# The first marks of a gate table compare an fp32 ruler instead of an fp16 copy of it

## The diff under test

The comparison of G_A reads the constant tile itself, in fp32, instead of the fp16 copy G_IOTA. The output stays fp16, and the two values of each partition that the instruction takes (the key and the gate's part) stay fp32. The copy is still made, and G_B's comparison still reads it. The numbers 0..127 are the same in both types.

```diff
                         for t in range(GC):
                             for l in range(2):
-                                ins = v.tensor_scalar(G_A[:, b, t, l, :], G_IOTA, E_T[:, 0, ds(n * GC + t, 1)],
+                                ins = v.tensor_scalar(G_A[:, b, t, l, :], cst("iota"), E_T[:, 0, ds(n * GC + t, 1)],
                                                       G_PARTS[:, l, ds(n * GC + t, 1)], ALU.is_equal, ALU.mult)
```

## The computation

```python
cand_i = i_top[:, :, 0, :, None] * PEER_N_KEYS + i_top[:, :, 1, None, :]
best_s, best_pos = lax.top_k(cand_s, PEER_TOPK)
experts = jnp.take_along_axis(cand_i, best_pos, axis=-1)
g = jax.nn.softmax(best_s, axis=-1)
act = jax.nn.gelu(jnp.einsum('thkd,td->thk', expert_u[experts], xb))
wgt = g * act
return jnp.einsum('thk,thkd->td', wgt, expert_v[experts])
```

## Baseline

| | |
|---|---|
| median of 3 runs | 3155.89 us (3154.53 to 3173.46) |
| profiled execution | 3161.19 us, its span 3159.1 us |
| busy in the span | PE 96%, PEld 62%, DVE 59%, ACT 29%, POOL 47% |
| the marks of G_A (L2237) | from 1997.4 to 2425.4 us, 1024 instructions, 362.2 us busy |
| their share of the chain that ended last | 6% of the span |

### Profiler output for the unedited kernel

How to read it: one execution, slowest core, us unless ns; L and a number is a source line. 1 busy time by engine, 2 the same in 40 slices (tenths; PEclk the granted TensorE clock), 3 DMA queues, 4 the chain that set the end, 5 groups by cost and what they waited for, 6 DMA issues and landing times.

```text
span 3159.1 us, 41049 instructions
## 1 busy us (share of the span) xinstructions
PE 3035.3 (96%) x15372; PEld 1964.9 (62%) x15516; DVE 1873.9 (59%) x3819; ACT 931.1 (29%) x1464; POOL 1477.4 (47%) x788
## 2 busy tenths in 40 slices
PE   8999998999999999998999999999999999999998
PEld 6888786687667877886777444444444444444444
DVE  6433597647554342016522999799997366555664
ACT  2001225523641011024223232433333322222222
POOL 4664469856025664567456433433332344433342
PEclk9998998999999999999999999999999999999999
DMA  4222122123332232222133444445555755566551
GB/s 144 107 80 99 65 105 53 44 75 103 128 127 107 98 110 89 85 107 74 55 110 130 160 159 151 158 197 199 199 199 199 263 197 192 198 213 212 200 193 59
DMA packets 139832, 429.99 MB, mean 136 GB/s; under 512 B 8641, under 2 KB 79425, under 8 KB 116545
## 3 DMA queue, kind: packets, MB, share of 16 engines
q1 hardware_dynamic: 125216, 353.40, 31.4%
q10 hardware_dynamic: 7200, 68.68, 5.2%
q0 software_dynamic: 7296, 6.31, 0.9%
HBM read 358.10 MB, written 73.40 MB: 137 GB/s over the span
## 4 chain that ended last, share of the span: by engine, by line
PE 75%; DVE 16%; issue 6%; ACT 1%; DMA 1%; DVEq 1%; SPq 0%; POOL 0%; ACTq 0%; POOLq 0%
PE bank L1093 11%; PE bank L1094 11%; PE bank L1095 11%; DVE work L2237 6%; PE bank L659 4%; PE bank L655 4%; PE bank L654 4%; PE bank L687 3%; PE bank L682 3%; PE bank L683 3%; PE bank L913 3%; PE bank L908 3%; PE bank L909 3%; PE bank L783 2%; DVE hF L1739 1%
## 5 line engine op out<-in xcount | busy, mean ns | idle before, releaser
L2428 POOL TENSOR_TENSOR work<-ring,work 128x4096 bf16<-128x4096 f32 x64 | 509.7, 7964 | 891.9 <-ACT work L1539 891.9
L1093 PE MATMUL bank<-work 128*128 128x512 bf16 x2005 | 763.0, 381 | 5.7 <-DVE work L2266 2.7
L1094 PE MATMUL bank<-work 128*128 128x512 bf16 x2005 | 763.5, 381 | 3.2 <-ACT work L1550 1.0
L1095 PE MATMUL bank<-work 128*128 128x512 bf16 x1990 | 757.7, 381 | 2.2
L2452 POOL CAST w_parts<-ring 128x1024 fp32r<-128x1024 f32 (+3 forms) x212 | 232.0, 1095 | 654.8 <-DMA ring<-in_wstream 158.5
L2454 POOL TENSOR_TENSOR w_parts<-ring,w_parts 128x1024 fp32r<-128x1024 f32 (+3 forms) x212 | 515.1, 2430 | 17.0
L2266 DVE TENSOR_TENSOR work<-hF,work 128x512 bf16<-128x512 f32 x128 | 307.8, 2405 | 252.7 <-ACT work L1624 249.6
L2237 DVE TENSOR_SCALAR work<-work 128x128 f16<-128x128 f16 x1024 | 362.2, 427 | 0.0
L1095 PEld LDWEIGHTS bank<-work 128*128 128x128 bf16 x2048 | 200.8, 98 | 243.3 <-issue 2.8
L1093 PEld LDWEIGHTS bank<-work 128*128 128x128 bf16 x2048 | 200.9, 98 | 239.6 <-issue 6.2
L1094 PEld LDWEIGHTS bank<-work 128*128 128x128 bf16 x2048 | 200.7, 98 | 235.5 <-issue 3.0
(11 more groups left out here) (346 smaller groups left out, 4869.0 us busy)
## 6 DMA issues: line engine op xcount, KB each, us to landing
ring<-in_wstream SPq DMA_DIRECT2D x128, 2048.0 KB, 7.7
hidden<-hF ACTq DMA_DIRECT2D x32, 1024.0 KB, 3.9
gates<-work ACTq DMA_DIRECT2D x16, 2048.0 KB, 8.2
hF<-hidden SPq DMA_DIRECT2D x32, 1024.0 KB, 6.7
work<-gates SPq DMA_DIRECT2D x32, 1024.0 KB, 10.1
rpb_tiles<-in_rpb POOLq DMA_DIRECT2D x192, 16.0 KB, 2.4
work<-rpb_tiles POOLq DMA_DIRECT2D x24, 128.0 KB, 4.8
ring<-in_wstream SPq DMA_DIRECT2D x5, 512.0 KB, 3.9
```

Of the source, the lines that this page charges most:

```text
L1093: pe.matmul(out, a(0), b(0), start=(start and k == 0), stop=False)
L1094: pe.matmul(out, a(0), b(1), start=False, stop=False)
L1095: mm = pe.matmul(out, a(1), b(0), start=False, stop=(stop and k == n - 1))
L2428: nc.gpsimd.tensor_tensor(SPLIT[:, p, 1, :], ring[:, p, :], SPLIT[:, p, 0, :], ALU.subtract).then_inc(lo, 1)
```

## Timing with the edit

Change in run time: +1.3%.

The changed kernel takes 3200.1 us (median of 4 runs, 3190.04 to 3211.03) against 3155.21 us for the kernel before (4 runs): a ratio of 1.0134, 95% interval 1.0086 to 1.0182. Over more runs the medians are 3191.21 us (6 runs) and 3157.53 us (17 runs), a ratio of 1.0102, 1.0067 to 1.0138.

The account below looks back on a forecast made before the run. The prediction took VectorE to bound the sixteen slots of marks, with TensorE already waiting. 1024 marks at 0.032 us more each sum to 33 us, for a forecast of 3189 us, from 3167 to 3203.

Parts of the forecast that it names:

- VectorE bounds the stage: In the sixteen slots of marks: VectorE is busy all 26.35 us of a slot, while TensorE has 24.31 us of work.
- The fp32 form waits for GpSimd just as long: Batch of marks beside GpSimd's 7.97 us subtraction: fp32 was expected to wait as fp16 does, 7.7 us.
- strongest way to the other side: Marks' stage: fp32 comparison runs one column a cycle without waiting for GpSimd; slot 25.5 us, kernel near 3142 us.
- The price of a mark: Each of 1024 marks: 0.15 + 2 x 0.05 = 0.25 us in fp32 against 0.225 us, taken as 0.032 us more.
- the allowance of 7 ns: In a mark's price: rounding of small numbers, taken as worth a few ns more, giving 0.032 us a mark.
- TensorE stands 4 us a slot: In the slots of marks: TensorE's wait grows from 2.0 to 4 us a slot with the fp32 ruler.
- No later stage gives it back: After the marks: later stages are bound by TensorE, so none recovers the time lost in the slots.
- The sum: Whole kernel: 1024 marks x 0.032 us = 33 us more, all on the path.
- the two outcomes that the prediction held likeliest: Whole kernel: slower by over 1%, chance 0.56, and within 1%, chance 0.40.

## Review

### Why the prediction was right

**The cause of the outcome.** The 1024 marks, VectorE instructions that compare a ruler of 128 columns with a key, take 0.033 us more each when the ruler is fp32: 362.2 us busy became 396.2 us, and the stage that they fill grew from 428.2 to 462.3 us. With an fp32 copy of the ruler in the tile of the fp16 one the stage was as long (463.0 us). With marks of 64 columns instead of 128, which leaves out half of the keys, the fp32 kernel was back at the time of the kernel before (3155.88 us, ratio 0.9994, 0.9969 to 1.0020; the stage 428.6 us), so the columns are the whole of it: 64 of them cost 16 ns from fp16 and 33 ns from fp32. The Trainium skill, VectorE: DVE Perf Modes, the perf-mode tier table, has tensor_scalar twice as fast in bf16 as in fp32, at four elements a cycle against two. These runs, with fp16 in place of bf16, agree on the ratio of two, and show that an fp32 source with an fp16 output goes at the slower rate.

**VectorE bounds the stage: right.** The prediction read from one slot of 26.35 us that VectorE never paused and that TensorE had 24.31 us of work. With 28.52 us a slot VectorE still never paused, and the 34.1 us of the stage are 2.1 us for each of its 16 slots. The proof is a pair of runs in which GpSimd's subtraction covered half of its columns and took 4.1 us: VectorE's work with the fp16 ruler fell to 22.6 us, the slot stopped at TensorE's 24.3 us, and the same fp32 ruler then cost 6.6 us of stage in place of 34.1.

**The fp32 form waits for GpSimd just as long: right.** The batch beside GpSimd's 7.96 us instruction took 7.8 us more than a quiet batch, as with fp16 (7.7 us), and 3.8 us more when that instruction took 4.1 us. The prediction's strongest way to the other side was that the fp32 comparison falls to the rate of G_B's (2.27 us for 2048 columns, 1.1 ns a column) and no longer waits for GpSimd, with an end near 3142 us. Neither half happened: a column of the fp32 ruler costs 0.5 ns (33 ns for 64), and the wait stayed. The Trainium skill, GPSIMD Engine Reference, Key points, says that GpSimd and VectorE share interfaces to SBUF and that VectorE instructions in a 2-port mode contend there. Both forms wait here, for nearly the whole of GpSimd's instruction, which agrees with that if both run in such a mode; the mode itself is seen in no trace.

**The price of a mark: right in size, with a step that its rows don't carry.** The prediction built an fp32 mark from a cast (0.15 us) and two values for each partition (0.05 us each), which gave 0.25 us, took 0.225 us for the fp16 mark, and put 0.032 us where these differ by 0.025, calling the rest rounding. That the allowance of 7 ns came within 1 ns is luck, as far as its rows go. Start to start, a mark is (2117.86 - 2110.72) / 32 = 0.223 us with fp16, as the 7.21 us of a batch hold the end of its last mark, and (2144.94 - 2136.74) / 32 = 0.256 us with fp32. The difference is 0.033 us. The bare rows would have given 26 us for the kernel, 8 too few. Short instructions are priced by the distance of their starts, over as many as there are, and not by a sum of two-digit durations.

**TensorE stands 4 us a slot: right where its clock stayed full, too much elsewhere, and without effect.** In the slot from 2108.20 to 2136.74 us of the changed kernel TensorE was busy for 24.46 us at a clock of 1.00 and stood 4.1 us of the 28.54. In the next slot it was busy for 26.15 us and stood only 2.4, as its clock had fallen: to 0.50 from 2138 to 2141 us. The prediction had no such loss in it. The matmuls around the wait, in the changed kernel (PE timeline):

```profile
2132.35 0.38 PE L1094 MATMUL bank<-work 128*128 128x512 bf16 x1
2132.56 0.38 PE L1095 MATMUL bank<-work 128*128 128x512 bf16 x1
2137.05 1.06 PE L1117 MATMUL bank<-work 128*128 128x128 f16 x16 [4.11 <-DVE work L2241]
...
2138.74 0.63 PE L1095 MATMUL bank<-work 128*128 128x512 bf16 x1
2139.17 0.63 PE L1093 MATMUL bank<-work 128*128 128x512 bf16 x1
```

Matmuls of 512 columns start 0.43 us apart there and 0.21 to 0.22 us before the wait: 1.2 instead of 2.4 GHz. This cost nothing, as TensorE still had time to spare before VectorE's next signal: the two slots are equally long.

**No later stage gives it back: right.** From the start of the last comparison for G_B (L2241) to the end of the span it took 733.5 us before and 731.8 us after.

**The size.** The sum was 33 us, and in the traces the stage grew by 34.1 us. The executions of each kernel fall into two groups: near 3191 and 3207 us with the change, near 3156 and 3171 us before it, so that like groups are 35 to 36 us apart. The first median, 3200.1 us against 3155.21 us, is 45 us up, because two of its four executions were of the high group. That event was not in the prediction's sum, and it brought the median within 3 us of the upper end of the forecast range, 3203 us. Over more runs the ratio is 1.0102 (1.0067 to 1.0138), which is at the border of 1% between the two outcomes that the prediction held likeliest. In the trace of such an execution TensorE ran at half of its clock (1.2 instead of 2.4 GHz) from about 353 to 383 us, and the first mark came 17.5 us later than in the kernel before.

### What to carry to other kernels

Where an engine never pauses in a stage, price a change of one of its short instructions by the distance of starts, and multiply it by the count; then look how much slack the next engine has, since that is all that can be won and the point beyond which a saving is worth nothing. Width of the source counts even in instructions of 128 columns, of which most of the time (0.19 of 0.22 us here) is fixed. Before a difference of one per cent is put down to a change, split both spans at the place of the change: what passed before it isn't the change's.

### What the runs showed of the hardware

- One tensor_scalar of VectorE that comes upon a tensor_tensor of GpSimd waits for nearly the whole of it: 7.7 us of 7.97 with an fp16 source, 7.8 of 7.96 with fp32, and 3.8 of 4.1 when GpSimd had half the columns. The longest single tensor_scalar of the kernel before lasts 8.09 us, where most last 0.30. That wait, once a slot, is 29% of the slot of 26.35 us, far more than the change. Halving it took 35.4 us off the stage, and then TensorE was the bound.
- TensorE's clock fell to half for some 3 us behind some of its waits in this stage, and the length of the wait alone doesn't tell behind which. In the changed kernel it fell behind waits of 4.11 us (0.66 from 2137.05 to 2140 us) and 2.41 us (0.50 from 2165.61 to 2168.5 us), and stayed at 1.00 behind one of 2.58 us (from 2194.15 to 2197 us). In the kernel before it stayed at 1.00 behind a wait of 1.89 us that ended at 2111.03 us, and fell behind one of 1.99 us (0.65 from 2216.64 to 2220 us).
- The half clock around 370 us is in four of the eight traces and not in the others; in both kinds the matmuls that it falls on (L755) began after the same wait of 0.68 us. With it they took 28.5 to 29.3 us, without it 15.7. What starts it stays open; no run was made for it.
